# A transformer kernel's B mixer as one list of slots, and a new order at the stage seams

**Profiler page.** How to read it: one execution, slowest core, us unless ns; L and a number is a source line. 1 busy time by engine, 2 the same in 40 slices (tenths; PEclk the granted TensorE clock), 3 DMA queues, 4 the chain that set the end, 5 groups by cost and what they waited for, 6 DMA issues and landing times.

```text
span 2853.4 us, 43901 instructions
## 1 busy us (share of the span) xinstructions
PE 2686.8 (94%) x15554; PEld 2317.8 (81%) x15554; DVE 1849.8 (65%) x2617; ACT 1459.5 (51%) x2295; POOL 145.0 (5%) x231
## 2 busy tenths in 40 slices
PE   6899998999899989999998889999999999998998
PEld 6888887888688868878887578888887887877787
DVE  4766657666566676666664656676656666666665
ACT  3545535455455455455543554555555545554644
POOL 0000000000000020000000300000011000001000
PEclk9999999999999999999998999999999999999999
DMA  4346642456566435656654056656545665652664
GB/s 130 104 149 195 190 119 85 162 171 197 170 176 189 145 125 171 184 171 195 193 166 151 1 158 188 204 157 192 154 133 171 197 194 169 188 158 100 184 186 136
DMA packets 575822, 457.02 MB, mean 160 GB/s; under 512 B 19276, under 2 KB 537956, under 8 KB 575716
## 3 DMA queue, kind: packets, MB, share of 16 engines
q1 hardware_dynamic: 573124, 453.47, 53.1%
q10 hardware_dynamic: 2560, 2.10, 0.3%
q0 software_dynamic: 32, 0.02, 0.0%
HBM read 452.37 MB, written 1.07 MB: 159 GB/s over the span
## 4 chain that ended last, share of the span: by engine, by line
issue 67%; PE 18%; DVE 6%; ACT 4%; POOL 2%; DVEq 1%; POOLq 1%; DMA 1%; ACTq 0%; SPq 0%
DVE lo_a L433 2%; PE acc L684 2%; PE gu L653 2%; PE tp L671 1%; PE gu L671 1%; ACT hi_a L421 1%; PE gu L1329 1%; POOL small L2090 1%; PE tp L675 1%; PE gu L1331 1%; PE gu L1330 1%; POOL arena L1137 1%; ACT xT L536 1%; PE gu L675 1%; POOLq L2089 1%
## 5 line engine op out<-in xcount | busy, mean ns | idle before, releaser
L433 DVE TENSOR_TENSOR lo_a<-raw_a,hi_a 128x2048 fp32r<-128x2048 f32 (+1 forms) x313 | 711.5, 2273 | 392.8 <-ACT hi_a L421 391.5
L421 ACT ACTIVATE hi_a<-raw_a 128x2048 fp32r<-128x2048 f32 (+1 forms) x313 | 590.8, 1888 | 137.8 <-PE acc L1359 24.0
L671 PE MATMUL tp<-xT,hi_a 128*128 128x512 f32 x1760 | 437.8, 391 | 0.0
L671 PE MATMUL gu<-xT,hi_a 128*128 128x512 f32 x1600 | 397.9, 391 | 0.0
L671 PEld LDWEIGHTS tp<-xT,hi_a 128*128 128x128 f32 x1760 | 322.8, 188 | 61.9
L671 PEld LDWEIGHTS gu<-xT,hi_a 128*128 128x128 f32 x1600 | 294.1, 188 | 56.9
L684 PE MATMUL acc<-hi_b,h_hi 128*128 128x512 f32 x800 | 313.8, 392 | 0.0
L684 PE MATMUL acc<-lo_b,h_hi 128*128 128x512 f32 x800 | 313.7, 392 | 0.0
L684 PE MATMUL acc<-hi_b,h_lo 128*128 128x512 f32 x800 | 311.2, 389 | 0.0
L444 DVE TENSOR_TENSOR lo_b<-raw_b,hi_b 128x1024 fp32r<-128x1024 f32 x220 | 268.2, 1219 | 6.7 <-ACT hi_b L440 6.7
L675 PEld LDWEIGHTS tp<-xT,lo_a 128*128 128x128 f32 x1760 | 240.0, 190 | 17.6 <-DVE lo_a L433 0.5
(11 more groups left out here) (316 smaller groups left out, 4193.6 us busy)
## 6 DMA issues: line engine op xcount, KB each, us to landing
raw_a<-in_ffn_w_in SPq DMA_DIRECT2D x352, 512.0 KB, 5.6
raw_b<-in_ffn_w_out SPq DMA_DIRECT2D x176, 512.0 KB, 3.6
raw_a<-in_w_in SPq DMA_DIRECT2D x52, 512.0 KB, 4.7
raw_a<-in_w_gate SPq DMA_DIRECT2D x44, 512.0 KB, 4.8
raw_a<-in_w_up SPq DMA_DIRECT2D x44, 512.0 KB, 6.1
raw_b<-in_w_down SPq DMA_DIRECT2D x44, 512.0 KB, 3.6
raw_a<-in_w_out SPq DMA_DIRECT2D x24, 512.0 KB, 4.2
raw_a<-in_c_w_in SPq DMA_DIRECT2D x24, 512.0 KB, 4.6
```

What stands on the lines that cost most here:

```text
L421: nc.scalar.activation(a_view(hi_a, par)[:, :, 0:width], a_view(raw_a, par)[:, :, 0:width], ACT.Copy).then_inc(a_hi, 1)
L433: nc.vector.tensor_tensor(a_view(lo_a, par)[:, :, 0:width], a_view(raw_a, par)[:, :, 0:width], a_view(hi_a, par)[:, :, 0:width].bitcast(F3 ...
L671: nc.tensor.matmul(banks[:, e, :], w_hi[:, kt, e * P:(e + 1) * P], xT[:, :, kt, :], start=(kt == 0), stop=False)
```

**Old kernel.**

- time, median of 3 runs: 2852.12 us (2851.22 to 2858.66)
- profiled execution, its own time: 2855.15 us
- its span: 2853.4 us
- mean granted clock of TensorE: 0.975
- TensorE busy: 2686.8 us (94%)
- VectorE, ScalarE, GpSimd busy: 1849.8, 1459.5, 145.0 us
- HBM read: 452.37 MB, 159 GB/s over the span
- `keep_warm`, 48 filler products (line 514): 8.1 us busy

**Computes.**

```python
def nsa_attention(h, w_in, w_out, cmp_pos, cmp_w1, cmp_w2, rel_table):      # mixer B
    q, kc, vc, ks, vs, kw, vw, gate = jnp.split(h @ w_in, splits, axis=-1)
    kc_b = compress_kv(to_kv(kc), cmp_pos[0], cmp_w1[0], cmp_w2[0])  # blocks of 32, stride 16, 2-layer MLP
    vc_b = compress_kv(to_kv(vc), cmp_pos[1], cmp_w1[1], cmp_w2[1])
    p_cmp = masked_softmax(s_cmp, cmp_end[None, :] <= t[:, None])    # s_cmp = q @ kc_b * scale
    o_cmp = p_cmp @ vc_b
    o_slc = selected_block_attention(q, ks, vs, sel_idx, rel_table)
    o_win = banded_attention(q, kw, vw, rel_table, B_WINDOW)
    g = jax.nn.sigmoid(gate)
    o = g[..., 0:1] * o_cmp + g[..., 1:2] * o_slc + g[..., 2:3] * o_win
    return o.reshape(B, S, -1) @ w_out
```

**Modification.** Mixer B becomes one list of 15 slots (`B_SLOTS`) and four out slots, worked through in half-slot steps p. The w1 slots stand at places 4 to 7, and the compression's other steps hang on steps 17 to 26. The 16 attention units start at step 26, one a step, in the helpers of the other mixers; a pair's two branches are summed in one pass of `woven_values_pe`. Out slices 0 to 5 stand at steps 33 to 45 (`B_OUT`). On VectorE a unit's softmax comes ahead of the unit before's reciprocal. The filler products and the old attention pipeline are dropped. Scores of units 6 and later go to the banks of `gu`.

At the start of every stage (all kinds), ScalarE copies both token tiles before it squares either, each copy raises the semaphore that was raised by four copies, and the row broadcast (`rows_pe`) stands behind the first products instead of inside them.

```diff
-    "B": (11, 19, 16, 8),
+    "B": (15, 19, 16, 8),
+B_SLOTS = (("c", 0), ("c", 1), ("q", 0), ("q", 1), ("w1", 0), ("w1", 1), ("w1", 2), ("w1", 3), ("q", 2), ("q", 3),
+           ("g", 0), ("k", 0), ("k", 1), ("v", 0), ("v", 1))
+B_OUT = {33: 0, 35: 1, 37: 2, 39: 3, 41: 4, 45: 5}
...
         def pre_act(act, s):
                     for kt in range(4 * h, 4 * h + 4):
-                        ins = nc.scalar.activation(xT_hi[:, kt, t * P:(t + 1) * P], turn_bank[:, t, h, kt % 4, :],
-                                                   ACT.Copy, scale=col(kt))
-                    ins.then_inc(turn_hi, 1)
+                        nc.scalar.activation(xT_hi[:, kt, t * P:(t + 1) * P], turn_bank[:, t, h, kt % 4, :],
+                                             ACT.Copy, scale=col(kt)).then_inc(turn_hi, 1)
+            for t in range(NT):
                 square_x(act, s, t)
...
         def first_products(pe, s, target, w_hi, w_lo):
             for part in range(3):
                 for q in range(2):
-                    if part != 1:
-                        pe.wait_ge((turn_hi, None, turn_lo)[part], (4 * s.pre + 2 + q + 1, None, 2 * s.pre + q + 1)[part])
-                    if part == 2 and q == 1:
-                        rows_pe(pe, s)
+                    if part == 2:
+                        pe.wait_ge(turn_lo, 2 * s.pre + q + 1)
                     for kt in range(4 * q, 4 * q + 4):
+                        if part == 0:
+                            pe.wait_ge(turn_hi, 16 * s.pre + 8 + kt + 1)
...
+        def b_pe(pe, s):
+            pre_pe(pe, s)
+            for i in range(KINDS["B"][0]):
+                if i < 2:
+                    proj_pe(pe, s, i)
+                elif proj_modes(s)[i] == "w":
+                    w1_pe(pe, s, i)
+                else:
+                    woven_proj_pe(pe, s, i)
+            for p in range(30, 46):
+                if p not in B_OUT:
+                    middle_pe(pe, s, p)
+                    end_pe(pe, s, p)
+                    continue
+                k = B_OUT[p]
+                pe.wait_ge(o_lo, s.pair0 + k + 1)
+                if k % 2 == 0:
+                    pe.wait_ge(a_lo, s.a0 + KINDS["B"][0] + k // 2 + 1)
+                if k == 0:
+                    pe.wait_ge(soft_ready, s.unit0 + last_early(s) + 1)
+                out_slice_pe(pe, s, k // 2, k % 2, p)
+            out_pe(pe, s, (3,))
...
+        def ahead_b(split, eng, s, p):
+            hi = {31: 16, 36: 17, 40: 18, 46: 19}
+            if split is lo_slot_a:
+                p -= 1
+            if p in hi or (p % 2 == 0 and p < 30):
+                ahead_a(split, eng, s.a0 + (hi[p] if p in hi else p // 2 + 1))
...
         def b_act(act, s):
+            for p in b_steps():
...
+                if p == 3:
                     proj_done(act, s.proj0)
                     act.wait_ge(zsh_clear, 1)
                     shift_rows(act, 0)
+                if p in (6, 9):
+                    m = (p - 6) // 3
                     act.wait_ge(z_ready, m + 1)
                     nc.scalar.activation(oT_hi[:, 4 * m:4 * m + 4, :], zpos[m].rearrange("p (k t) -> p k t", k=4), ACT.Copy)\
                         .then_inc(z_hi, 1)
+                if p == 6:
+                    proj_done(act, s.proj0 + 1)
+                    shift_rows(act, 1)
...
+                if p == 24:
+                    proj_done(act, proj_no(s, 11))
+                    dup_keys(act, kT2, range(0, 4))
+                if p == 26:
+                    proj_done(act, proj_no(s, 12))
+                    dup_keys(act, kT2, range(4, 8), k_dup2)
+                if scored(s, p - 1) is not None:
+                    exp_act(act, s, scored(s, p - 1))
...
+                ahead_b(hi_slot_a, act, s, p)
...
         def b_dve(dve, s):
+            for p in range(2, 48):
...
+                ahead_b(lo_slot_a, dve, s, p)
+                compress_dve(dve, s, p)
+                if scored(s, p) is not None:
+                    woven_soft_dve(dve, s, scored(s, p))
+                if scored(s, p - 1) is not None:
+                    if scored(s, p - 3) is not None:
+                        dve.wait_ge(prob_ready, s.unit0 + scored(s, p - 3) + 1)
+                    rden_dve(dve, s, scored(s, p - 1))
```

More of the change, by code:

```diff
@@ L53 @@
 EPS2 = 1e-6
-WARM_CMP = 12
-WARM_ATT = 12
 BG = 4
@@ L188, in build_block @@
             n = KINDS[s.kind]
-            proj, a, units, pairs = proj + n[0], a + n[1], units + n[2], pairs + n[3]
+            proj, a, units, pairs = proj + n[0] - (4 if s.kind == "B" else 0), a + n[1], units + n[2], pairs + n[3]
             gains += s.kind != "hybrid"
@@ L372, in slot_sources @@
             n_out = OUT_SLOTS[s.kind]
+            if s.kind == "B" and B_SLOTS[min(i, 14)][0] == "w1":
+                m, half = B_SLOTS[i][1] // 2, B_SLOTS[i][1] % 2
+                src = T["b_cmp_w1_2"][0, m].rearrange("(k p) n -> p k n", p=P)[:, half * 8:half * 8 + 8, :]
+                return [(k0, 256, src[:, k0:k0 + 4, :]) for k0 in (0, 4)]
             if i < n_proj:
@@ L389, in proj_columns @@
                 return first + 256 * r, SSM_HEADS if kind == "dt" else 256
[L390 to L393, removed]
+            if s.kind == "B":
+                kind, r = B_SLOTS[i]
+                first = {"c": 1024, "q": 0, "k": 1536, "v": 1792, "g": 2560, "w1": 0}[kind]
+                return first + (512 if kind in "kv" else 256) * r, 48 if kind == "g" else 256
             if s.kind == "A":
@@ L398, in proj_columns, with proj_no @@
             return 256 * i, 256
+        def proj_no(s, i):
+            return s.proj0 + i - (4 if s.kind == "B" and i > 7 else 0)
         def slot_words(s, i):
@@ L667, in ffn_in_pe @@
                     .then_inc(a_used, 1)
+                rows_pe(pe, s)
                 return
@@ L937, in last_out_pe @@
             return mm
[L939 to L946, removed]
         def unit(s, w):
@@ L982, in turn_probs_pe @@
[L982 to L1021, removed]
@@ L1025, in attention_steps @@
[L1025 to L1048, removed]
-                    pe.wait_ge(soft_ready, s.unit0 + W)
-                    out_pe(pe, s, (k - W,))
-                if k == 0:
-                    proj_done(pe, s.proj0 + KINDS[s.kind][0] - 2)
-                    proj_done(pe, s.proj0 + KINDS[s.kind][0] - 1)
-                if 0 <= k - 2 < W:
-                    values_pe(pe, s, k - 2)
@@ L1244, in woven_scores_pe @@
             for i in unit_slots(s, w)[0]:
-                proj_done(pe, s.proj0 + i)
-            if s.kind in ("A", "hybrid") and w == 0:
+                proj_done(pe, proj_no(s, i))
+            if DUPS[s.kind] and w == 0:
                 pe.wait_ge(k_dup, 16 * (s.dup0 + DUPS[s.kind]))
+            if s.kind == "B" and w == 1:
+                pe.wait_ge(k_dup2, 64)
             if s.kind == "hybrid":
@@ L1282, in woven_values_pe @@
             g = s.unit0 + w
-            _, _, _, (v, c0, c1), _ = unit(s, w)
-            proj_done(pe, s.proj0 + unit_slots(s, w)[1])
+            pair = (w - 1, w) if s.kind == "B" else (w,)
+            for i in unit_slots(s, w)[1]:
+                proj_done(pe, proj_no(s, i))
             pe.wait_ge(pt_act, g + 1)
-            for hh, c in ((0, c0), (1, c1)):
+            for hh in range(2):
                 bank = tp[slice(64 * hh, 64 * hh + 64), 1, :]
-                nc.tensor.matmul(bank[:, 256:512], v[:, 0, c:c + HD], probT[:, g % 2, hh * 256:(hh + 1) * 256],
-                                 start=True, stop=False)
-                mm = nc.tensor.matmul(bank[:, 384:512], v[:, 1, c:c + HD], probT[:, g % 2, 512 + hh * P:512 + (hh + 1) * P],
-                                      start=False, stop=True)
+                for j in pair:
+                    v, c = unit(s, j)[3][0], unit(s, j)[3][1 + hh]
+                    probs_t = probT[:, (s.unit0 + j) % 2, :]
+                    nc.tensor.matmul(bank[:, 256:512], v[:, 0, c:c + HD], probs_t[:, hh * 256:(hh + 1) * 256],
+                                     start=(j == pair[0]), stop=False)
+                    mm = nc.tensor.matmul(bank[:, 384:512], v[:, 1, c:c + HD], probs_t[:, 512 + hh * P:512 + (hh + 1) * P],
+                                          start=False, stop=(s.kind != "B"))
+                if s.kind == "B":
+                    head = 2 * (w // 2) + hh
+                    q = slice(32 * (head % 4), 32 * (head % 4) + 32)
+                    mm = nc.tensor.matmul(bank[:, 256:512], vcb[q, head // 4, :], pcT[q, head // 4, :], start=False, stop=True)
             mm.then_inc(o_ready, 1)
         def middle_pe(pe, s, p):
-            if scored(s, p - 3) is not None:
+            if scored(s, p - 3) is not None and s.kind != "B":
                 woven_values_pe(pe, s, scored(s, p - 3))
@@ L1308, in end_pe @@
                 ssm_end_pe(pe, s, p)
+            if s.kind == "B":
+                if scored(s, p - 3) is not None and scored(s, p - 3) % 2:
```

(165 more changed lines are left out.)

271 lines of the change are left out of this document (70 added, 201 removed).

**Forecast.** TensorE was taken to set the time, busy back to back outside its waits. From 2852 us, 20 us for mixer B and 17 us for the seams came off, giving 2815 us, range 2796 to 2836 us.

**After the run.** The kernel needs nearly the same time, 0.24% less.

The kernel after takes 2848.68 us (median of 17 runs, 2842.60 to 2854.79), the kernel before beside it 2855.92 us (17 runs, 2851.10 to 2865.55): a ratio of 0.9976, 95% interval 0.9966 to 0.9986, so 4 to 10 us faster. The forecast was 2815 us, with 2796 as its lower and 2836 as its upper end.

A forecast was written before the change was run, and what follows sets the result against it.

The forecast's parts named there:

- The seams: Sixteen stage seams: copies moved ahead of squares, one wait per copy; first products end 1 us or more earlier, about 17 us.
- Mixer B: Woven stage: a ceiling near 39 us less new waits of some 12 to 20 us, so about 20 us gained.
- the idle time of the old phases: Mixer B's four phases of 65, 43, 65 and 30 us: idle TensorE time, together 25.5 us, counted in the ceiling.
- the filler products: Mixer B: the 48 `keep_warm` products, 8.1 us of busy TensorE time that weaving drops.
- some clock: Mixer B: about 5 us in the ceiling for the clock; the compression phase ran at a granted clock of 0.70.
- a ceiling of 39 us: Mixer B: most that weaving could gain, 25.5 + 8.1 + about 5 us; not all was expected to come.
- 12 to 20 us for new waits: Mixer B: waits expected from w1 slots amid projections, eight shift DMAs before a split, and key copies just before first scores.
- Attention and out slices side by side: Mixer B: attention's last steps run beside out slices; part of the weaving gain, no separate size given.
- The other side: Woven stage: ScalarE and VectorE lists lock in w1 and key-copy slots; 64 us lost, near 2879 us; slower by over 0.3%: 0.05.

**Why the prediction was wrong.**

The main cause of the measured outcome: mixer B, which was to become 20 us shorter, became 9.6 us longer, 219.8 us in place of 210.2 us. The new order at the stage seams alone makes the kernel 15 us faster (2842.45 against 2857.66 us, ratio 0.9942), and the rewritten mixer B gives half of that back. Its largest part that could be undone alone is the order of the products of probabilities and values. Issued half by half of the output, they no longer overlap; issued unit by unit again, mixer B takes 212.8 us and the kernel 2842.29 us (ratio 0.9948), about what the seams give alone. So weaving gained nothing.

- **The seams: 17 us expected.** The size came near (15 us with the seams alone, 12 to 21 us by the interval), but not in the way that the forecast took, so it was luck. The forecast let the first products of each of the sixteen stages end 1 us or a little more earlier. TensorE's wait for ScalarE's copies did fall, from 27.7 to 5.2 us over the span with the seams alone. But 19.2 us came back over the span as new waits for the low part of the second slot's weights, and TensorE's idle time outside mixer B stayed what it was (118.7 and 118.0 us). Where the clock was at its upper level in both kernels, a stage became 0.3 to 0.6 us shorter. What fell is the time that the low clock costs outside mixer B, from 49.7 to 32.7 us (half of the products' time at a granted clock of 0.5 is counted). The forecast had no clock term for the seams. At one seam one wait of 3.3 us became 1.3 us and the clock stayed up; that the shorter waits are the reason at all seams is not shown.
- **Mixer B: 20 us of gain expected, 9.6 us of loss measured.** This is the step that failed. It took the idle time of the old phases (25.5 us), the filler products (8.1 us) and some clock (5 us) as a ceiling of 39 us, and took off 12 to 20 us for new waits. None of the three terms came out:
  - *Work.* Counting each product from its start to the next one's, and its time at the low clock by half, the filler was 5.7 us of work, and it is gone. Yet the products take 168.9 us of such work as before (168.6). The forecast put nothing down for the attention products in their new helper. They are the same in number, but the products of probabilities and values took 19.6 us before and take 22.9 us after. Before, the two halves of the output of a pair's first unit stood next to each other and ran side by side: four and four products took 0.70 us, as two and two do. With the order put back these products take 17.8 us and all work is 163.6 us. The other 2.7 us or so are small rises of many products; no run isolates them.
  - *Idle time.* The compression's latencies did go (3.9 and 3.2 us). New waits took their place: 7.7 us ahead of the first w1 product and 5.4 us inside the w1 slots, where it was 2.9 before, and the turns of the probabilities wait 11.1 us in place of 8.2. In all, the stage is idle 33.5 us instead of 30.1. The forecast named the place (eight shift DMAs on ScalarE ahead of a split) and let the new waits take off at most 20 us; it did not see that they would use up all of the idle time that weaving removed. Without the shift DMAs and their wait mixer B took 213.4 us, so that chain is worth 6.4 us in the profiled executions. With the w1 slots one place later and the queued split put first, the gap moved to the next slot (6.4 us), and behind it the w1 weights were late; a slot of 1 MB is used up in 2.9 us of products.
  - *Attention and out slices side by side.* The forecast let the slices run in the gaps of the attention steps. There were none worth it: a pair of units took 8.2 us before with 1.2 us of idle time, and takes 11.5 us after with 3.1 us of slices in it and 1.0 us idle. With two slices moved into the last steps, mixer B stayed at 219.0 us.
  - *Clock.* The forecast gave back 5 us; the low clock costs 17.4 us in place of 11.6 in the profiled executions. It follows the 7.7 us gap, falls again at the narrow gate and compressed-score products, and again at the last attention steps. With the w1 slots later, the split first and the values unit by unit, the work was 162.4 us, but the low clock cost 28.4 us and the kernel stayed at a ratio of 0.9962. What sets the clock there was not isolated.
- **The other side.** The strongest way to a slower kernel was that ScalarE's and VectorE's lists lock each other, with 4 us of wait for each of the sixteen attention units, 64 us in all. The turns of the probabilities wait 11 us in all, so it did not come at that size, but ScalarE's list did hold the w1 slots.
- **The range.** Its upper end, 2836 us, is 16 us under the 2852 us that it started from, less than the seams alone were to give; it had no room for a mixer B that became slower. A further 4 us are the start itself: 2852 us was the median of three runs, and 17 runs of the same kernel gave 2855.92 us.

**What to carry to other kernels.**

Weaving two phases pays only for the time in which the bounding engine is idle in at least one of them: read that from the windows before counting the second phase as hidden. A wait removed at one semaphore can come back at the next: before booking it as a gain, add up idle time and clock of the whole stage. When a helper is reused or a loop turned inside out, look at which small products stood next to each other; TensorE may have run them side by side. And a list that an engine works through in order makes every later split wait for the slowest chain that is queued ahead of it, so a short slot placed early needs its chain finished and its weights loaded before that.

**What the runs showed of the hardware.**

Products of 64 output columns for the lower and the upper half of the output partitions, issued next to each other, overlapped in full: 0.70 us for four and four against 0.70 us for two and two. The Trainium skill, TensorEngine Tiling (Array Packing), section Key Properties, says that tiles operate independently and can execute in parallel. The trace agrees for products that stand next to each other, and adds that the order of issue decides it. With another unit's products for the same half and a product of 32 input rows in between, each half took its own time, 0.70 us for two and two; with the product of 32 input rows alone in between, in the kernel before, each half took its own time as well (0.79 us from 1594.18 to 1594.97 us, and again from 1595.54 us).

TensorE's clock fell to the lower level while the engine was never idle. In the windows view of the kernel after, this stretch is busy in 13.70 of 13.70 us at 0.50 (1.2 GHz):

```profile
1515.40:1529.10 13.70, 13.70 (x66) 13.70 (x66) 4.81 (x10) 2.92 (x4) 0.00 (x0) 0.50 0.26 78
```

In the 7.4 us ahead of it (from 1508.0 us) TensorE had no idle time either. Its last products ahead of the fall were the 48-column gate products, from 1511.07 us; they and the 32-column score products of the compression (1517.18 to 1524.19 us) ran on into the stretch. The kernel before shows the low clock behind its gate slot too, from 1520.5 to 1527.3 us. A full busy row therefore does not show that the clock is at its upper level; the column for the clock does.
